# Tanh of the convolution slabs written to their PSUM banks, in a two-layer hybrid transformer block

**Trace summary.** One profiled execution on the slowest core, in us unless ns is written; L12 is line 12 of the kernel. 1 busy time (PEld: TensorE's weight loads), 2 busy tenths in 40 slices (PEclk: granted clock), 3 DMA queues, 4 the chain that ended last, 5 costly groups with the idle time before them and its releaser, 6 DMA issues.

```text
span 1072.0 us, 20058 instructions
## 1 busy us (share of the span) xinstructions
PE 1053.5 (98%) x8193; PEld 981.7 (92%) x8194; DVE 603.4 (56%) x1110; ACT 563.5 (53%) x892; POOL 683.6 (64%) x359
## 2 busy tenths in 40 slices
PE   8999999999999999999999999999999999999997
PEld 6999999898898999999999989989988979999996
DVE  6789778455656631223358879784647545212334
ACT  7645964434656544444464567634346555444443
POOL 3887769637794457754477949685277644686442
PEclk9999999999999999999999999999999999999999
DMA  8544545534543655565555535545155355555553
GB/s 298 171 162 141 188 138 168 163 97 157 197 163 132 214 196 186 192 196 193 187 181 174 172 128 168 157 159 158 68 201 189 115 177 187 189 194 197 187 190 115
DMA packets 63339, 183.40 MB, mean 171 GB/s; under 512 B 18576, under 2 KB 19088, under 8 KB 63248
## 3 DMA queue, kind: packets, MB, share of 16 engines
q1 hardware_dynamic: 47936, 172.48, 48.1%
q10 hardware_dynamic: 15312, 9.64, 3.2%
HBM read 179.47 MB, written 2.62 MB: 170 GB/s over the span
## 4 chain that ended last, share of the span: by engine, by line
PE 72%; DVE 18%; DMA 3%; ACT 2%; POOL 2%; issue 2%; DVEq 1%; ACTq 0%; SPq 0%; POOLq 0%
PE psum L541 22%; PE psum L542 21%; PE psum L543 21%; DVE sb_conv L2063 2%; DVE psum L2155 2%; DVE sb_y L2153 2%; DMA sb_raw<-weights 2%; DVE sb_region_c L1950 1%; DMA sb_vx<-m_dram 1%; DVE sb_conv L2070 1%; DVE sb_tiny L2040 1%; PE psum L1144 1%; POOL sb_low L438 1%; ACT sb_high L428 1%; DVE sb_m L2121 1%
## 5 line engine op out<-in xcount | busy, mean ns | idle before, releaser
L438 POOL TENSOR_TENSOR sb_low<-sb_raw,sb_high 128x1024 fp32r<-128x1024 f32 x257 | 626.2, 2456 | 296.1 <-ACT sb_high L428 282.2
L428 ACT ACTIVATE sb_high<-sb_raw 128x1024 fp32r<-128x1024 f32 x322 | 339.6, 1062 | 354.1 <-DMA sb_raw<-weights 321.5
L541 PE MATMUL psum<-sb_h_both,sb_high 128*128 128x256 f32 x1640 | 456.6, 278 | 5.1 <-issue 1.6
L543 PE MATMUL psum<-sb_h_both,sb_low 128*128 128x256 f32 x1640 | 453.6, 277 | 0.0
L542 PE MATMUL psum<-sb_h_both,sb_high 128*128 128x256 f32 x1640 | 453.4, 276 | 0.0
L541 PEld LDWEIGHTS psum<-sb_h_both,sb_high 128*128 128x128 f32 x1640 | 308.0, 188 | 8.4 <-issue 3.1
L542 PEld LDWEIGHTS psum<-sb_h_both,sb_high 128*128 128x128 f32 x1640 | 308.1, 188 | 0.9
L543 PEld LDWEIGHTS psum<-sb_h_both,sb_low 128*128 128x128 f32 x1640 | 308.0, 188 | 0.0
L438 DVE TENSOR_TENSOR sb_low<-sb_raw,sb_high 128x1024 fp32r<-128x1024 f32 x65 | 83.6, 1286 | 90.4 <-ACT sb_high L428 90.1
L2357 DVE SCALAR_TENSOR_TENSOR sb_sq<-sb_th,psum 128x512 f32<-128x512 f32 x22 | 15.1, 688 | 107.9 <-ACT sb_th L1674 107.9
L542 PE MATMUL psum<-sb_low,sb_ff_high 128*128 128x512 f32 x176 | 69.6, 395 | 0.0
(11 more groups left out here) (317 smaller groups left out, 1599.7 us busy)
## 6 DMA issues: line engine op xcount, KB each, us to landing
sb_raw<-weights SPq DMA_DIRECT2D x322, 512.0 KB, 3.3
sb_pre_gain<-pre_gains ACTq DMA_DIRECT2D x6, 512.0 KB, 4.3
sb_post_gain<-post_gains ACTq DMA_DIRECT2D x6, 512.0 KB, 4.2
sb_kx<-mem SPq DMA_DIRECT2D x2, 512.0 KB, 4.7
sb_x<-x SPq DMA_DIRECT2D x1, 1024.0 KB, 11.0
t_dram<-sb_sq ACTq DMA_DIRECT2D x4, 256.0 KB, 2.9
out<-sb_x SPq DMA_DIRECT2D x4, 256.0 KB, 2.2
m_dram<-sb_m ACTq DMA_DIRECT2D x8, 64.0 KB, 4.2
```

The lines of the kernel that those rows point to most:

```text
L428: nc.scalar.activation(high[n % HIGHS], raw[n % RAWS], ACT.Copy).then_inc(high_ready, 1)
L438: eng.tensor_tensor(low[k], raw[k], high[n % HIGHS].bitcast(F32), ALU.subtract).then_inc(low_ready[k], 1)
L541: pe.matmul(out, a[0], b[0], start=start, stop=False, **kw)
L543: return pe.matmul(out, a[1], b[0], start=False, stop=stop, **kw)
```

**Starting point.**

| what | value |
|---|---|
| time, median of three (range) | 1073.93 us (1073.45 to 1075.32) |
| the profiled execution, and its span | 1073.77 us, 1072.0 us |
| TensorE matmul busy | 1053.5 us, 98% |
| VectorE busy | 603.4 us, 56% |
| ScalarE busy | 563.5 us, 53% |
| GpSimd busy | 683.6 us, 64% |
| chain that ended last | TensorE 72%, VectorE 18%, DMA 3% |
| granted TensorE clock | 0.998 |

**Task.**

```python
def _causal_conv_silu(x, w):
    K = w.shape[0]
    S = x.shape[1]
    xp = jnp.pad(x, ((0, 0), (K - 1, 0), (0, 0)))
    y = xp[:, 0:S] * w[0]
    for j in range(1, K):
        y = y + xp[:, j:j + S] * w[j]
    return jax.nn.silu(y)
...
    qkv = _causal_conv_silu(b_qkv, conv_w)
    bq, bk, bv = jnp.split(qkv, [B_QK, 2 * B_QK], axis=-1)
    bq = _l2norm(bq.astype(jnp.float32).reshape(B, S, GDN_HEADS, GDN_DK))
    bk = _l2norm(bk.astype(jnp.float32).reshape(B, S, GDN_HEADS, GDN_DK))
```

**Patch.** The tanh of a slab is written over the slab's own PSUM bank, and the product reads it there. The bank is now released by the product, not by the last tap, and the tanh no longer waits for a buffer. For slabs 3, 9 and 10 tanh and product are moved ahead of where they stood in the lists of ScalarE and VectorE.

```diff
+TANH_SOONER = (3, 9, 10)
...
-                    wide(("bk", i), h, (dve_conv, ("tap", 0, i)))
+                    wide(("bk", i), h, (dve_conv, ("silu", i)))
...
-                    wide(("bq", i), h, (dve_conv, ("tap", 0, 4 + i)))
+                    wide(("bq", i), h, (dve_conv, ("silu", 4 + i)))
...
-                    wide(("bv", i), h, (dve_conv, ("tap", 0, 8 + i)), ((2, 3, 4, 0)[i],))
+                    wide(("bv", i), h, (dve_conv, ("silu", 8 + i)), ((2, 3, 4, 0)[i],))
...
                 def conv_tanh(j):
                     act.wait_ge(*dve_conv.at(layer, ("tap", 0, j)))
-                    if j >= 2:
-                        act.wait_ge(*dve_conv.at(layer, ("silu", j - 2)))
-                    nc.scalar.activation(th[:, j % 2, :], flat(conv[:, 2 * j:2 * j + 2, :]), ACT.Tanh, scale=0.5)\
+                    nc.scalar.activation(bank(CONV_SLOTS[j]), flat(conv[:, 2 * j:2 * j + 2, :]), ACT.Tanh, scale=0.5)\
                         .then_inc(act_conv.sem, act_conv.mark(("tanh", j)))
...
-                    if 1 <= j <= 12:
+                    if j >= 1 and j - 1 not in TANH_SOONER:
                         conv_tanh(j - 1)
...
                 for j in range(4):
                     conv_step(j)
+                conv_tanh(3)
...
                 conv_step(9)
                 normalise(1, 3)
+                conv_tanh(9)
                 conv_step(10)
 
                 for j in range(HEADS // 2):
                     copy(flat(pt0[:, 2 * j:2 * j + 2, :]), bank(("pt0", j)), pe_att, ("pt0", j), act_att, ("pt0", j), 2)
+                conv_tanh(10)
                 act.wait_ge(*dve_gdn.at(layer, ("kk", 3)))
...
-                    V.scalar_tensor_tensor(out=c2, in0=th[:, j % 2, :], scalar=1.0, in1=c2, op0=ALU.add, op1=ALU.mult)\
+                    V.scalar_tensor_tensor(out=c2, in0=bank(CONV_SLOTS[j]), scalar=1.0, in1=c2, op0=ALU.add, op1=ALU.mult)\
                         .then_inc(dve_conv.sem, dve_conv.mark(("silu", j)))
...
-                    if j >= 1:
+                    if j >= 1 and j - 1 not in TANH_SOONER:
                         conv_silu(j - 1)
...
+                        if c == 0 and j == 0:
+                            conv_silu(3)
                 conv_step(4)
...
                     for g in (2 * j - 16, 2 * j - 15):
                         gram("kk", g, m_up, m_scale)
+                conv_silu(9)
                 conv_step(10)
+                conv_silu(10)
```

**Predicted.** The prediction took TensorE to bound the kernel where the change acts, and summed +2.2 +2.5 +0.3 -1.4 = +3.6 us to 1077.5 us, range 1074.8 to 1080.0 (faster 0.08, same 0.17, slower 0.75).

**Effect.** About level: a run takes 0.23% more time than it did.

The changed kernel takes 1076.94 us (median; 1075.17 to 1079.63) against 1074.68 us (1072.10 to 1077.90) for the kernel before, measured beside it: a ratio of 1.0023, 95% interval 1.0014 to 1.0032, so 2.3 us slower.

A forecast was written before the change was run, and what follows sets the result against it.

The forecast's parts named there:

- the shorter products pay only where TensorE waits for them: All 24 products: some 1.0 us shorter each, nearly all off TensorE's path; counts once, in layer 1.
- 1.4 was forecast: Layer 1, first query slab: slab 3's bank comes free at about 631.3, cutting TensorE's 1.65 us wait: minus 1.4 us.
- the same release: Layer 0, slab 3's bank for the first query slab: released about 0.3 us late, a loss of 0.3 us.
- slab 9's bank would stall the fourth pair of transposes: Softmax transposes need slab 9's product, behind eight gate operations: stall of 2.2 us in layer 0, 2.5 in layer 1.
- slab 7's shorter product pull the gate operations: Ahead of slab 9's product: the eight gate operations come 1.2 us sooner in layer 0, 0.9 in layer 1.
- ScalarE's later stores of the gate matrix: Stores issue behind slab 10's tanh, 2.4 us later; the elimination behind them follows TensorE and absorbs nothing.
- The other side: VectorE's norm chain runs far enough ahead for slab 9's product; only the 1.4 us gain remains: 1072.5 us; faster 0.08.

**Why the prediction was right, and what its sum missed.**

The main cause of the 2.3 us: in both layers TensorE waits for slab 9's bank, which is now held until VectorE's product. The fourth pair of softmax transposes waited 2.95 and 2.96 us for it; that cost 3.15 us in layer 0 and 3.1 in layer 1, and 1.3 more by half clock behind it in layer 1. A second late release stands right behind and hides in its shadow: slab 11's bank, which the second gram of queries and keys takes. Only 1.1 us of that one are seen, in layer 0, since the first wait has used up the rest.

Neither is the cause alone. With slab 9's tanh back in SBUF and its bank released by the taps, the first wait was gone, the second became 4.3 us, and the kernel took 1079.87 us (1.0053 of the kernel before). With slab 11 back in SBUF too, 2.9 us of the second were left, and 1076.20 us (1.0016). With ScalarE's stores of the gate matrix put ahead of the tanh of slab 10 alone, the first wait stayed, and the kernel took 1076.58 us (1.0021). With slab 9 back in SBUF and the stores first, the waits were 0 and 1.28 us, and the kernel took 1072.19 us (0.9976; 0.9962 to 0.9989). So of the second release's 4.3 us some 3 are ScalarE's order, which the change had turned round, and some 1.35 the hold of slab 11's bank. With the first wait and that order undone, the rest of the change shows as a gain of 2.4 us. Its one trace shows 2.0 us of gain at the query slabs of layer 1, less 0.6 us at a claim just before them, but does not account for the 2.4 place by place.

Point by point, against the 1077.5 us that were forecast (range 1074.8 to 1080.0), a loss of 3.6 us:

- *That the shorter products pay only where TensorE waits for them* held. They fell from 1693 to 680 ns, VectorE lost 19 us of busy time, and the first and third query slabs of layer 1 gained 2.35 us, where 1.4 was forecast: TensorE's wait of 1.65 us for the bank of slab 3 went, and with it a later one of 0.3 us for a weight part.
- *That the same release would come 0.3 us late in layer 0* was about right in the trace of the change, 0.15 us. It isn't steady: in three of the experiments this step was 1.0 to 1.15 us, as a small scaling ahead of slab 3's product took 0.97 or 0.98 us in place of 0.17.
- *That slab 9's bank would stall the fourth pair of transposes by 2.2 and 2.5 us* was right in its mechanism and short in size: the two cost 3.15 and 3.1 us. The forecast let slab 7's shorter product pull the gate operations, which stand ahead of slab 9's product, forward by 1.2 us in layer 0; two small scalings of the key norms gave 1.0 us of that back, taking 0.65 and 0.70 us in place of 0.17 each.
- *That ScalarE's later stores of the gate matrix delay VectorE's elimination as much as TensorE, so that nothing of the stall is absorbed* was the step that failed. The stores did leave later, at 154.88 against 153.08. But the gathered matrix that starts the elimination landed almost as early as before (its first operation at 170.29 against 170.10, with TensorE 3.2 us later), so TensorE's waits for the elimination, at the attention products and behind them, vanished: 2.05 us back in layer 0, 1.85 in layer 1.
- *The sum left out two costs*: half clock behind the stall in layer 1, 1.3 us, and the wait for slab 11, 1.0 us. ScalarE's order, which was counted for the elimination, also delays slab 11's taps (through the weight parts and GpSimd's scale of the keys behind the stores), and TensorE needs that bank; before, TensorE took it within 0.1 us of the last tap's end. Larger stalls and these two (some 4 us in all) and the larger gains (some 5 us) nearly cancel. That the loss of 2.3 us came out as near as this to the 3.6 us that were forecast is therefore luck in part, though the main loss was seen rightly.
- *The other side, that VectorE's lead would free slab 9 in time*, did not come about by the change. Brought about by moving slab 9's product ahead of the key norms, it made the kernel 1080.80 us, not the 1072.5 us named, since the wait for slab 11's bank then stood open at 4.1 us. Some 1072 us came only with slab 9's release moved back to the taps and the stores put first.

What stays open: why the gather of the gate matrix took 3.8 us from its issue to its reader, in place of 5.4, was not tried. No run had the stores first and slab 9's product early with the tanh in PSUM, so whether PSUM for all twelve slabs could gain as much is not shown. Nor is it shown why the same wait of 2.95 us left the clock at full in layer 0 of the changed kernel's trace.

**What to carry to other kernels.**

Before a buffer's release is moved to a later reader, follow each next claim of that buffer, and the chain that ends in the new release, through every in-order engine it crosses: here the gain was real, and two claims out of twelve a layer, with ScalarE's order behind the second, gave it all away. When a wait is removed and the time doesn't fall, look for the next wait on the same engine: the first may only have hidden it, and a pair has to be removed together to be judged. A stall of TensorE has to be costed with the clock behind it, not by its length alone.

**What the runs showed of the hardware.**

**A VectorE product with both inputs in SBUF waits for a GpSimd subtraction, and the wait shows as its duration.** In the kernel before the 24 products took 0.67 to 2.84 us. The sixteen over 1.3 us began while GpSimd subtracted weight parts, and each ended 0.55 us after that subtraction did. Of the eight of 0.67 to 0.69 us five began with GpSimd idle, one within 0.1 us of the change from one subtraction to the next, and two in the midst of a GpSimd memset, which reads nothing. With one input in PSUM all 24 take 0.68 to 0.69, also the twelve that began during a subtraction. The small scaling of the key norms has the same trouble. After, first GpSimd's operation, which ends at 149.25, then VectorE's, which ends at 149.27:
```profile
146.87 2.38 POOL L439 TENSOR_TENSOR sb_low<-sb_raw,sb_high 128x1024 fp32r<-128x1024 f32 x1 [2.87 <-ACT sb_high L429]
...
148.57 0.70 DVE L2114 TENSOR_SCALAR sb_tiny<-sb_tiny 128x8 f32<-128x8 f32 x1
```
and in the kernel before, with GpSimd idle from 149.69 on:
```profile
150.24 0.17 DVE L2110 TENSOR_SCALAR sb_tiny<-sb_tiny 128x8 f32<-128x8 f32 x1
```
The Trainium skill, page "SBUF — State Buffer", section "Who interferes with whom", says so: a VectorE instruction with two SBUF inputs contends with a GpSimd instruction that reads SBUF, and a scaling may do so too where it can use both of VectorE's ports; whichever begins second is blocked until the first ends. The traces agree, with 1.69 us on average against 0.68 for the products, and with the two that were not held by the memset.

**TensorE's clock fell behind eleven of twelve waits of 2.9 us and more, and behind none of 1.1 to 1.65 us.** In the traces of the changed kernel and the six experiments the granted clock was full after waits of 1.11, 1.27 and 1.28 us (and after 1.65 us in the kernel before). It went to 1.2 of 2.4 GHz after 11 of 12 waits from 2.92 to 5.58 us; the one exception, 2.95 us in layer 0 after the change, shows that equal waits need not cost the same.
